# A two-block network on one core: first-stage GEMM blocks as products of parts, and norm rates applied after the products

**Profiler page.** The page is one execution under the profiler, slowest core; times in us unless marked ns, Lnnn a source line. Parts: engine busy times, 40 slices in busy tenths (PEclk is TensorE's granted clock), DMA queues, the critical chain, the costliest instruction groups (busy, mean ns, idle before and its releaser), DMA issues.

```text
span 2901.4 us, 44881 instructions
## 1 busy us (share of the span) xinstructions
PE 2684.7 (93%) x18983; PEld 2051.8 (71%) x18983; DVE 1158.1 (40%) x1749; ACT 769.8 (27%) x984; POOL 0.2 (0%) x4
## 2 busy tenths in 40 slices
PE   7989888879799888879999999999999999999998
PEld 6854333337543433349999889999899898898998
DVE  0331010023410110045566756555555658564554
ACT  1110000012200000033344432243443444322433
POOL 0000000000000000000000000000000000000000
PEclk9999999999899999989999999999999999999999
DMA  8479999991489999965564432345455544322453
GB/s 274 160 291 421 425 425 425 425 379 60 186 351 425 426 425 426 425 231 175 200 220 133 131 102 75 117 153 200 156 199 179 182 149 142 102 74 89 166 183 131
DMA packets 286228, 684.55 MB, mean 236 GB/s; under 512 B 11962, under 2 KB 217586, under 8 KB 236660
## 3 DMA queue, kind: packets, MB, share of 16 engines
q1 hardware_dynamic: 279792, 669.03, 60.9%
q10 hardware_dynamic: 6276, 13.17, 1.3%
HBM read 681.11 MB, written 1.05 MB: 235 GB/s over the span
## 4 chain that ended last, share of the span: by engine, by line
PE 71%; DMA 19%; DVE 5%; ACT 2%; issue 1%; DVEq 1%; ACTq 1%; SPq 0%; POOLq 0%
PE psum L416 69%; DMA weight_ring<-in_w_gate 14%; DMA weight_ring<-in_w_up 3%; DMA weight_ring<-in_w_down 2%; PE psum L424 2%; DVEq L548 1%; DVE weight_ring_parts L1736 1%; PE psum L674 1%; DVE arena L2861 0%; SPq L1596 0%; ACT weight_ring_parts L1728 0%; ACTq L979 0%; DVE arena L2887 0%; ACT h_tok L1710 0%; ACT arena L739 0%
## 5 line engine op out<-in xcount | busy, mean ns | idle before, releaser
L416 PE MATMUL psum<-weight_ring,arena 128*64 128x512 f32 (+1 forms) x2496 | 558.7, 551 | 75.4 <-DMA weight_ring<-in_w_gate 39.1
L416 PE MATMUL psum<-x_chan_parts,weight_ring_parts 128*128 128x256 f32 x2944 | 566.9, 283 | 11.0 <-DVE arena_parts L1808 6.3
L1736 DVE TENSOR_TENSOR weight_ring_parts<-weight_ring,weight_ring_parts 128x2048 fp32r<-128x2048 f32 x186 | 425.8, 2290 | 350.6 <-ACT weight_ring_parts L1728 348.5
L416 PE MATMUL psum<-weight_ring_parts,arena_parts 128*128 128x256 f32 (+1 forms) x2272 | 556.5, 325 | 0.0
L416 PE MATMUL psum<-arena 64*64 64x64 f32 (+6 forms) x4616 | 488.6, 335 | 31.3 <-DVE arena L1512 15.8
L416 PEld LDWEIGHTS psum<-weight_ring,arena 128*64 128x64 f32 (+1 forms) x2496 | 253.7, 148 | 371.6 <-issue 356.7
L1728 ACT ACTIVATE weight_ring_parts<-weight_ring 128x2048 fp32r<-128x2048 f32 x186 | 356.5, 1917 | 579.2 <-POOLq L528 416.4
L416 PEld LDWEIGHTS psum<-x_chan_parts,weight_ring_parts 128*128 128x128 f32 x2944 | 471.5, 191 | 14.7 <-issue 8.3
L416 PEld LDWEIGHTS psum<-arena 64*64 64x64 f32 (+3 forms) x4616 | 260.6, 141 | 235.1 <-issue 208.2
L416 PEld LDWEIGHTS psum<-weight_ring_parts,arena_parts 128*128 128x128 f32 x2272 | 400.9, 189 | 35.1
L416 PE MATMUL psum<-weight_ring_parts,x_chan_parts 128*128 128x256 f32 x2048 | 375.8, 286 | 2.2 <-DVE arena_parts L1808 2.2
(11 more groups left out here) (307 smaller groups left out, 1933.3 us busy)
## 6 DMA issues: line engine op xcount, KB each, us to landing
weight_ring<-in_w_gate SPq DMA_DIRECT2D x92, 1024.0 KB, 23.2
weight_ring<-in_w_up SPq DMA_DIRECT2D x92, 1024.0 KB, 22.9
weight_ring<-in_w_in SPq DMA_DIRECT2D x70, 1024.0 KB, 5.0
arena<-in_w_down SPq DMA_DIRECT2D x64, 1024.0 KB, 22.5
weight_ring<-in_w_down SPq DMA_DIRECT2D x64, 1024.0 KB, 23.2
weight_ring<-in_ffa_w_in SPq DMA_DIRECT2D x44, 1024.0 KB, 7.2
weight_ring<-in_ffb_w_in SPq DMA_DIRECT2D x44, 1024.0 KB, 6.4
arena<-in_w_gate SPq DMA_DIRECT2D x36, 1024.0 KB, 18.5
```

The source lines that it names most:

```text
L416: return nc.tensor.matmul(*args, **kw)
L1736: nc.vector.tensor_tensor(ring_parts[:, sl, :], ring[:, sl, :], f32(HIGH[buf]), ALU.subtract).then_inc(s_split, 1)
```

**Starting point.**

| what | value |
|---|---|
| median of 3 runs | 2906.15 us (2903.82 to 2906.2) |
| profiled execution, its own time | 2903.25 us |
| its span | 2901.4 us |
| TensorE matmul busy | 2684.7 us, 93% |
| VectorE busy | 1158.1 us, 40% |
| ScalarE busy | 769.8 us, 27% |
| HBM read | 681.11 MB, 235 GB/s over the span |
| mean granted TensorE clock | 0.976 |

**Task.**

```python
# first layer of the first network ("stage A" of the kernel)
mk = mem @ w_mem_k[layer]; mv = mem @ w_mem_v[layer]
proj = x @ w_in_a
u  = gelu(proj[..., :SG]); gv = layer_norm(gelu(proj[..., SG:2*SG]), g, b)
qm = proj[..., 2*SG:]
mix = spatial_gating(u, gv, sg_w, sg_b)
att = concat([mix, memory_attention(qm, mk, mv)]) @ w_out_a
x = layer_norm(ALPHA * x + att, ...)        # then route, moe_ffn, layer_norm

# each feed-forward of the second network
def rms_norm(x, g): return x * rsqrt(mean(x * x) + 1e-6) * g
def swiglu(h, w_in, w_out):
    gate, up = split(h @ w_in); return (silu(gate) * up) @ w_out
x = x + 0.5 * swiglu(rms_norm(x, g), w_in, w_out)
```

**Modification.** Stage A uses a ring of five loads and three high parts, splits its 15 weight blocks and its activations, and does three products for each. Loads of tables, spatial weights, router weights and norm rows are issued by SyncE, behind the first five weight blocks, instead of by ScalarE. In stage two, each feed-forward transposes the unscaled tokens; the rate of each token is computed beside that, is spread over the partitions by TensorE, and multiplies the gate's result ahead of the SiLU; the factor of the up half goes into the final residual. The transposition of the parameter rows moves from the start of stage two to that of stage B.

```diff
-        RING_OF = {"A": SLOTS, "moe0": EXPERT_SLOTS, "B": SLOTS, "moe1": EXPERT_SLOTS, "two": RAW}
+        RING_OF = {"A": RAW, "moe0": EXPERT_SLOTS, "B": SLOTS, "moe1": EXPERT_SLOTS, "two": RAW}
...
         def pe_a():
...
-            pe.gemm_chan(MEMT)
-            pe.gemm_tok(MEMT)
-            for _ in range(2 * SG // BLK):
-                pe.gemm_tok(XT)
-            pe.gemm_chan(XT)
+            mem, x = (MEM_H, MEM_L), (XH, X_L)
+            pe_chan(mem, 0)
+            pe_tok(mem)
+            for i in range(2 * SG // BLK):
+                pe_tok(x, None if i else KC // 2)
+            pe_chan(x)
...
-                pe.gemm_tok(CAT, first_inc=None if n else s_room)
-            pe.gemm_tok(MEMT)
+                pe_tok((CAT_H, CAT_L), first_inc=None if n else s_room)
+            pe_tok(mem)
...
         def s_a():
             s.e.dma_start(C[:, 0:P], a["tables1"][:, 0:P]).then_inc(s_load["ident"], 16)
             s.e.dma_start(H[:, :, :], a["mem"].rearrange("(t p) n -> p t n", p=P)).then_inc(s_load["mem"], 16)
             s.e.dma_start(X[:, :, :], a["x"].rearrange("(t p) n -> p t n", p=P)).then_inc(s_load["x"], 16)
-            s.e.dma_start(C[:, P:a["tables1"].shape[1]], a["tables1"][:, P:]).then_inc(s_load["tables1"], 16)
...
-            s.e.dma_start(WR[:, :, :], a["w_router"].rearrange("(k p) n -> p k n", p=P)).then_inc(s_load["router"], 16)
...
-            copy_channels(s, 0, MEMT, KC)
-            copy_channels(s, 0, XT, KC)
-            copy_piece(s, MK[0])
+            s_high(MEM_H, None)
+            s_part_high()
+            s_high(XH, None)
+            s_part_high()
+            s_part_high()
+            copy_piece(s, MK[0])
...
         def v_a():
             v_gb_free()
-            copy_channels(v, 1, MEMT, KC)
-            copy_channels(v, 1, XT, KC)
+            v_low(MEM_L, MEM_H, None)
+            v_part_low()
+            v_low(X_L, XH, None)
+            for _ in range(10):
+                v_part_low()
...
-            v_residual_and_stats()
+            v_low(CAT_L, CAT_H, None, 6)
+            v_residual_and_stats(lambda i: i < 3 and v_part_low())
...
         def sp_a():
...
-            sp.blocks(a["w_in_a"], 0, 2 * SG + MEM_W)
+            sp.blocks(a["w_in_a"], 0, (RAW - 2) * BLK)
+            sp.e.dma_start(C[:, P:a["tables1"].shape[1]], a["tables1"][:, P:]).then_inc(s_load["tables1"], 16)
...
+            sp.e.dma_start(WR[:, :, :], a["w_router"].rearrange("(k p) n -> p k n", p=P)).then_inc(s_load["router"], 16)
...
+            sp.blocks(a["w_in_a"], (RAW - 2) * BLK, 2 * SG + MEM_W)
...
         def pe_b():
             pe.stage("B")
+            pe_params()
...
         def v_b():
             v.stage("B")
+            v_params()
             v_add_experts(0)
...
         def pe_ffn():
-            entry = pe_turn_tokens()
+            entry = pe_turn_tokens(X, s_x)
...
+            def spread_rates():
+                pe.e.wait_ge(s_v2p, pe.c["v2p"].next())
+                b = pe.take()
+                pe.e.wait_ge(s_free[b], pe.emptied())
+                for t in range(T):
+                    last = pe.mm(ps[:, b, t * P:(t + 1) * P], RSTD[:, t:t + 1].broadcast_to([P, P]), ident,
+                                 start=True, stop=True)
+                last.then_inc(s_full[b], 1)
...
         def s_ffn(gain, ahead=None):
+            s_rate(0)
             s_high(XH, gain)
+            s_rate(1)
...
-                    nc.scalar.activation(FSIL[:, j, :], ps[:, b, 0:SEQ], ACT.Silu).then_inc(s_a2v, 1)
+                    s.e.wait_ge(s_v2a, s.c["v2a"].next())
+                    nc.scalar.activation(FSIL[:, j, :], FTMP[:, j, :], ACT.Silu).then_inc(s_a2v, 1)
...
         def v_ffn(gain, ahead=None):
             v_low(XL, XH, gain)
+            v_rates()
...
+                for j, (b, full) in enumerate(banks):
+                    v.e.wait_ge(s_full[b], full)
+                    nc.vector.tensor_tensor(FTMP[:, j, :], ps[:, b, 0:SEQ], RATE[:, :], ALU.mult).then_inc(s_v2a, 1)
...
-                    X[:, t, :], ps[:, 4 + 2 * t:6 + 2 * t, :].rearrange("p a b -> p (a b)"), 0.5, X[:, t, :],
+                    X[:, t, :], ps[:, 4 + 2 * t:6 + 2 * t, :].rearrange("p a b -> p (a b)"), HALF_RATE[:, t:t + 1], X[:, t, :],
...
         def pe_two():
-            pe_params()
             for l in range(layers_two):
                 pe_ffn()
...
         def s_two():
             for l in range(layers_two):
-                s_rms()
...
         def v_two():
             for l in range(layers_two):
-                v_rms(lambda: params(l))
                 if l == 0:
                     v_ffn_early()
```

More of the change, by code:

```diff
@@ L284, in build @@
         s_half = sem("expert_rows_used")
+        s_x, s_root_known = sem("tokens_ready"), sem("token_roots")
         s_exp = sem("sparse_exponentials")
@@ L300, in __init__ @@
                 self.e, self.name = eng, name
-                self.jobs, self.pieces = Ring(SLOTS), Ring(BANKS)
+                self.jobs, self.pieces = Ring(RING_OF["A"]), Ring(BANKS)
+                self.next_high, self.in_high = 0, {}
                 self.c = {k: Counter(s) for k, s in
@@ L305, in __init__ @@
                            ("hi", s_hi), ("split", s_split),
-                           ("gates", s_gates), ("half", s_half), ("exp", s_exp))}
+                           ("gates", s_gates), ("half", s_half), ("x", s_x), ("root", s_root_known), ("exp", s_exp))}
                 for k, s in s_load.items():
@@ L485, in wait_slot @@
                     used, old = self.before
-                    last = max(old.n - 1 - (old.n - 1 - q) % old.size for q in held)
+                    last = max(old.n - 1 - ((old.n - 1 - q) % old.size if q < old.size else
+                                            (old.n - 1 - (q - old.size)) % HIGHS) for q in held)
                     n = old.size + last + 1
@@ L582, in build @@
         PTR = lay(2, T, SEQ)
-        CAT = lay(KC, SEQ)
+        CAT, CAT_H = view(lay.at, KC, SEQ), lay(KC, SEQ, of=W_parts)
+        CAT_L, X_L, MEM_H, MEM_L = (view(lo, KC, SEQ, of=W_parts) for lo in (3584, 5632, 0, 7680))
         special = lay.at
@@ L659, in copy_channels, with pe_turn_tokens @@
                 last.then_inc(s_free[b], 1)
-        def pe_turn_tokens(src=H):
+        def pe_turn_tokens(src=H, ready=None):
             entry = pe.pieces.n
@@ L887, in v_take_acc, with v_residual_and_stats @@
             nc.vector.tensor_copy(dst, ps[:, 4, :].rearrange("p (c n) -> p c n", n=SEQ)).then_inc(s_acc_free, 1)
-        def v_residual_and_stats():
+        def v_residual_and_stats(ahead=None):
             for i in range(4):
+                if ahead is not None:
+                    ahead(i)
                 b = v.take()
@@ L947, in pe_a @@
             pe_scores(MH, mem_q, mem_k(0))
-            pe.gemm_chan(MEMT)
+            pe_chan(mem)
             pe.e.wait_ge(s_v2p, pe.c["v2p"].next())
@@ L976, in s_a @@
             s.e.dma_start(X[:, :, :], a["x"].rearrange("(t p) n -> p t n", p=P)).then_inc(s_load["x"], 16)
-            s.e.dma_start(C[:, P:a["tables1"].shape[1]], a["tables1"][:, P:]).then_inc(s_load["tables1"], 16)
-            s.e.dma_start(SGW[:, :, :], a["sg_w"].rearrange("g p q -> p g q")).then_inc(s_load["sgw"], 16)
-            s.e.dma_start(SGBR[:, :], a["sg_b"]).then_inc(s_load["sgw"], 16)
-            s_load_gb(a["sg_ln_g"], a["sg_ln_b"], SG)
-            s.e.dma_start(WR[:, :, :], a["w_router"].rearrange("(k p) n -> p k n", p=P)).then_inc(s_load["router"], 16)
[L982 to L985, removed]
-            copy_channels(s, 0, MEMT, KC)
-            copy_channels(s, 0, XT, KC)
-            copy_piece(s, MK[0])
+            s_high(MEM_H, None)
[4 more added lines that the diff above has]
+            copy_piece(s, MK[0])
+            s_load_gb(a["sg_ln_g"], a["sg_ln_b"], SG)
+            s_part_high()
             copy_piece(s, MV[0])
             for i in range(2 * SG // BLK):
+                s_part_high()
                 b = s.take()
@@ L1001, in s_a @@
             s_load_gb(a["ln1_g"][0], a["ln1_b"][0], D)
-            copy_channels(s, 0, CAT, 6)
+            s_high(CAT_H, None, 6)
             s_root_table()
+            s_part_high()
+            s_part_high()
             s.skip(4)
@@ L1048, in v_a @@
             nc.vector.nop().then_inc(s_v2p, 1)
-            v_take_acc(CAT[:, 6:8, :])
-            copy_channels(v, 1, CAT, 6)
-            v_residual_and_stats()
+            v_part_low()
+            v.e.wait_ge(s_acc_full, v.c["acc"].next())
+            mem_out = ps[:, 4, :].rearrange("p (c n) -> p c n", n=SEQ)
+            nc.vector.tensor_copy(CAT_H[:, 6:8, :], mem_out)
+            v.sync()
+            nc.vector.tensor_tensor(CAT_L[:, 6:8, :], mem_out, f32(CAT_H[:, 6:8, :]), ALU.subtract).then_inc(s_acc_free, 1)
+            v_low(CAT_L, CAT_H, None, 6)
+            v_residual_and_stats(lambda i: i < 3 and v_part_low())
         def g_a():
@@ L1067, in sp_a @@
             sp.blocks(a["w_mem_v"][0], 0, MEM_W)
```

(80 more changed lines are left out.)

16 lines of the change are left out of this document (3 added, 13 removed).

**Forecast.** The matmul engine was taken to set the first stage's pace. Gains of 11, 6, 10 and 10 us less 2 us gave 35 us; with 1 us off for new waits, 2872 us was predicted, range 2860 to 2886.

**Effect.** Faster: a run takes 1.4% less time than it did.

| | before | after |
|---|---|---|
| median time | 2906.18 us | 2863.89 us (2863.36 to 2865.43) |
| profiled execution, its own time | 2903.25 us | 2863.36 us |
| its span | 2901.4 us | 2861.6 us |
| VectorE busy | 1158.1 us | 1229.1 us |
| ScalarE busy | 769.8 us | 802.9 us |

The ratio of after to before is 0.9856, 95% interval 0.9839 to 0.9873: 42 us faster. The forecast was 2872 us, within 2860 to 2886.

What follows compares the result with a forecast made beforehand.

Steps and rivals of the forecast that it cites:

- the sum: Whole kernel: 11 + 6 + 10 + 10 - 2 = 35 us gained, less 1 us for new waits, giving 2872 us.
- late rates: Stage two, four feed-forward starts: square, root, reciprocal and scaling leave the path before the transposes, 2.5 us together, 10 us in all.
- The start: Stage one: with issues moved away, first product near 16 us instead of first block at 26.26 us, 10 us gained.
- The split blocks: Stage one: 5.72 us per split block instead of 6.96, 1.24 us cheaper; 11 us for nine, 6 us for five.
- The stretch between: Stage one, the fifteenth block, beside a norm chain: nothing counted for it.
- The lead through the expert stages: Expert loads move with stage one's end, about 27 us earlier; fewer early slots from a ring of five have slack.
- The step that names the gain: Feed-forward starts in stage two lose square, root, reciprocal and scaling before the transposes; 1.06 and 0.77 us of them shown.
- the down products hide the added vector work: Stage two feed-forwards: rates put on later add small vector work, hidden by the down products; no cost counted.
- The parameter rows: Parameter transposition ahead of stage B's residual: its first half, 1.22 us, can't overlap the last scatter; 2 us lost.
- the 1 us taken off for new waits: Whole kernel: allowance of 1 us for new waits, subtracted from the 35 us sum of gains.

**Why the prediction held, and where its terms were off.**

The forecast was a faster kernel by 34 us (2872 us), and it became 42 us faster (2863.9 instead of 2906.2 us). The range, 2860 to 2886 us, held the time, but the agreement of the sums hides terms that were off both ways: stage A, the first stage, gave less than forecast, and a part of the change that the sum left out gave the rest. That these cancelled is luck. A lead below is how much earlier the new kernel reaches a mark of the program.

**Main cause.** Over half of the gain, 22 of the 42 us, is made in stage A: with that stage alone changed the kernel took 2885.1 us instead of 2907.5. There, the order of the DMA issues lets the first product start earlier, and blocks split into parts are cheaper. The other large part is the late rates in the second network. In the kernel before, ScalarE issued tables, gains, router weights and norm rows ahead of its first copy. These are rows of the kernel before, from its timeline:

```profile
3.33 7.45 ACTq L979 DMA_DIRECT2D sg_bias_rows<-in_sg_b  x1
...
12.40 5.73 ACTq L982 DMA_DIRECT2D small<-in_b_router  x1
...
20.51 1.28 ACT L658 ACT_TABLE_LOAD   x1 [20.51 <-issue]
```

The issues of two small loads held its queue for 13.2 us, and the transposed tokens, long in PSUM, waited. With the issues put back on ScalarE the new kernel took 2877.2 us instead of 2863.9; with only the issues moved in the old kernel it took 2893.1 us instead of 2907.5. By both times the order is worth 13 to 14 us of the 42. By the marks it is 14.1 us in the old kernel, at the residual after the second expert stage (moe1), and 9.6 us in the new one at the start of the experts of moe0, the first expert stage, so what is left for the split products depends on which is counted first: they are 8 to 9 us net when they come on top of the moved issues (2885.1 us with all of stage A changed against 2893.1 us), and 12 us of lead at moe0's experts without the moved issues. The other parts are the late rates, 11 us, and the mixers, 4.5 us by the time with that edit alone and 6.6 us by the marks.

The order acts in two ways. In the old kernel the first weights were issued at 6.46 us and landed 9.9 us later, and the first product came at 26.26 us; with only the issues moved they landed 5.8 us after their issue, and the first product came at 12.26 us. So by estimate some 10 us of the 14 are ScalarE's queue, and some 4 us the earlier landing of the weights. Nor do the rows make the small size of a load the reason why its issue is long: a 1 MB load that SyncE issued at 7.57 us in the old kernel took 5.43 us to issue, and others of 1 MB at 40.66 and 47.57 us took 0.37 us each. The long issues stand in the stretch with many loads on the way. "DMA: Bandwidth & Descriptors" of the Trainium skill, section "Issuing engines are not separate DMA queues", says that the sequencer time to initiate a DMA is usually small relative to the DMA itself; at the start of this kernel it was not small: the issue took 7.45 us for the 6 KB load, and 5.73 us of the 13.5 us to landing for the 8 KB load.

**The start: forecast 10 us, 8.0 us measured.** The forecast put landing at 12 us, the high part at 14, the low part at 16 and the first product at 16. In the trace the weights landed at 13.37, the parts took 1.92 and 2.30 us, and the first product came at 18.30. The mechanism was right; the landing was 1.4 us later than estimated, and the parts with the pause behind them took 4.9 us where 4 were counted. What the forecast did not price by itself is what the split costs here, though its two parts stand in the sum: with whole-precision products and moved issues the first product came at 12.26 us. The split gives back 5 to 6 us at the start, since the first block has nothing to hide its two parts behind.

**The split blocks: forecast 11 and 6 us, 9.2 and 6.0 us measured.** A steady block took 5.72 us as in stage two, so the spacing carried over. The nine took 53.46 us rather than nine times 5.72, 51.5 us, because of the first: its result is copied 7.8 us after the first product, at a mean granted clock of 0.73 up to there, and the second result 5.70 us after that, at a clock of 1.00. With the start and the stretch below, stage A's projection ended 20.7 us earlier and not the 27 us of the forecast. A steady block is 48 products of 119 ns each, a whole-precision one 32 records of 217 ns: 18% less. "FP8 and Floating Point Precision" of the Trainium skill, section "TensorE Precision Notes", gives four passes for true float32. By that, three passes for four would make an estimated 5.22 us of 6.96; the trace has 5.72, and the measurement decides.

**The stretch between: forecast nothing, 2.5 us lost.** The chain of norm and softmax work on VectorE and ScalarE, from the end of the ninth block to the mix of the spatial gating, stayed as long as it was, 16.1 us. But TensorE's own block beside it was shorter, so it stood idle longer ahead of the mix. The stretches of the kernel after just before and in the mix (stretch, length, busy time and instructions of TensorE, weight load, VectorE, ScalarE and GpSimd, granted clock, DMA share, GB/s):

```profile
81.00:87.86 6.86, 3.29 (x29) 3.08 (x27) 6.50 (x15) 5.22 (x5) 0.00 (x0) 0.96 0.32 106
87.86:92.20 4.34, 4.34 (x26) 4.34 (x27) 4.10 (x16) 0.32 (x1) 0.00 (x0) 0.66 0.21 74
```

and those of the kernel before:

```profile
98.00:105.03 7.03, 6.31 (x27) 5.13 (x26) 6.50 (x15) 2.21 (x5) 0.00 (x0) 0.94 0.00 0
105.03:108.00 2.97, 2.97 (x26) 2.97 (x27) 2.83 (x11) 0.00 (x0) 0.00 (x0) 1.00 0.00 0
```

TensorE was busy 3.29 us of the 6.86 us before the mix, against 6.31 us of 7.03, and the granted clock in the mix was 0.66 instead of 1.00; 0.66 is the mean of time at 1.2 GHz and at 2.4 GHz. The same 24 products took 4.32 us instead of 2.94. "TensorE: Matmul & The Clock Gate" of the Trainium skill, section "What's actually happening", has these two levels, the lower one the default when the engine has been idle; the trace agrees, with 0.66 behind a stretch in which TensorE was busy 3.29 us of 6.86. With the issues on ScalarE again, TensorE was busy 5.61 us of the 7.67 before the mix, the clock in the mix was 1.00 and it took 2.93 us, so this loss isn't fixed to the split. The other 1.1 us are the high and low parts of the concatenated channels, which follow one another where one copy stood.

**The lead through the expert stages: held.** It was forecast to pass through undiminished although the ring of five frees fewer slots early. With stage A alone changed, the lead was 22.2 us at the start of moe0's experts and 23.4 us behind moe1. In the kernel after it grew by 2.8 us from the residual after moe0 to the one after moe1. Of that, 1.8 us lie in the routing of moe1, where the granted clock was 0.82 instead of 0.72 (columns as above; one row of the kernel before, then one of the kernel after):

```profile
782.00:812.00 30.00, 21.70 (x101) 17.25 (x102) 18.74 (x76) 5.81 (x10) 0.00 (x0) 0.72 0.86 350
```

```profile
762.00:790.00 28.00, 19.94 (x100) 15.52 (x102) 18.63 (x76) 5.81 (x10) 0.00 (x0) 0.82 0.92 375
```

This gain belongs to no edit that was found: in the six other kernels that were run, with and without the change to stage A, the way between the two residuals took 631.2 to 632.5 us, against 632.3 us before and 629.5 us after. Its cause stays open.

**Late rates: forecast 10 us, 11.1 us measured.** The four feed-forwards took 3.4, 2.4, 3.5 and 1.9 us less, and with everything but stage A changed 3.1, 2.4, 3.5 and 1.9 us less. The step that names the gain, square, root, reciprocal and scaling out of the chain ahead of the transposes, was right: the gap from residual to first low part went from 5.40 to 2.68 us. The forecast that the down products hide the added vector work was right but for a rest: TensorE waits for the first result of each feed-forward, as this row of what TensorE of the kernel after waited for in stage two has it (total us, times, longest us):

```profile
PE psum L418 <- DVE arena L1976: 3.0, 4, 0.8
```

**The parameter rows: forecast 2 us lost, 2.2 us measured.** The forecast was that the parameter transposition, moved ahead of stage B's residual, delays it. The residual after moe0 waits for the transposition and its copy; the lead fell from 21.5 to 19.3 us there.

**The step that failed** is the sum, which left an edit of the full change out (it isn't among the lines of the diff printed above): the wait for the accumulators in each mixer moves behind the products that don't need it. Its pause of 2.3 us stood in the trace of before, twice, in what TensorE waited for in stage two (total us, times, longest us):

```profile
PE psum L416 <- DVEq L548: 4.7, 2, 2.3
```

The two mixers were 2.1 and 4.5 us shorter after; moved alone in the old kernel the wait brought 4.5 us (2902.8 against 2907.2 us, with 0.3 to 8.4 us left open by the interval). Put back into the new kernel the time was 2876.4 us, 12.5 us more, of which only the two pauses, 4.7 us, can be laid to it. The profiled pair is 39.8 us apart where 34 were forecast: the mixers' 6.6 us and the 2.8 us of the expert stages stand against 6.3 us that the start, the nine blocks and the stretch behind them fell short. The rest is the late rates' 1.1 us above their term, the 1 us taken off for new waits, and small differences.

In all, by the marks of the two traces: start 8.0, split blocks 15.3, late rates 11.1, mixers 6.6, expert stages 3.5 gained; 2.5 and 2.2 lost: 39.8 us of the span.

**What to carry to other kernels.**

Read the first 20 us of a kernel by the queue that issues, not by the engine: here the loads issued ahead of the first copy cost about as much as cheaper products in the whole stage gave back. Cheaper products at the head of a stage pay for their own preparation first: price the unhidden parts of the first block, and the idle time that a shorter block leaves in front of the next work, against the gain per block. Go through a diff line by line, waits included, and ask of each moved wait what row of the trace it owns.

**What the runs showed of the hardware.**

- Issuing a load of 6 KB in 12 rows held ScalarE's queue for 7.45 us and SyncE's, in the kernel after, for 6.11 us; a load of 8 KB, broadcast to 128 partitions, for 5.73 and 3.58 us. With only the issues moved in the old kernel, the same two loads took 9.03 and 2.83 us to issue on SyncE's queue. A load of 1 MB took 0.45 and 0.49 us to issue on ScalarE's queue at 1.16 and 1.64 us, 5.43 us on SyncE's at 7.57 us, and 0.37 us there at 40.66 and 47.57 us. So the size of the load doesn't set the time; that the queue is full behind earlier loads fits these rows, but was not tried by itself.
- A product of parts, 128x256 with its own weights, came every 119 ns at a granted clock of 1.00.
- Sixteen mixers, two in each of eight profiled executions of kernels that differ there in one wait only, took 415.9 to 424.1 us. Where it was looked at, the longer one had the lower granted clock (0.92 against 0.97 over some 190 us). Differences under half a per cent of this kernel need the marks of the trace, not the time alone.
